# Two-layer block: the filter's spectrum taken at odd half steps of frequency, by parity

### What is the reference?

```python
def hyena_filter_spectra(l, ...):            # l = 256 tokens
    ...                                      # a small sine network, 3 layers
    filt = (hid @ w_out).reshape(l, 2, 2, 512) * decay
    kern = concatenate([filt[:, :, 0], zeros(1, 2, 512), filt[:0:-1, :, 1]])
    return rfft(kern)                        # 512 points, for each of two orders

def long_conv(z, spec):
    return irfft(rfft(z, n=2 * l) * spec, n=2 * l)[:l]

def hyena_mixer(hy, conv_w, conv_b, spec, skip):
    z, g1, g2 = split(short_conv(hy, conv_w, conv_b), 3)
    for n, gate in enumerate((g1, g2)):
        z = gate * (long_conv(z, spec[:, n]) + skip[n] * z)
    return z
```

### Which lines change?

The frequencies are the odd half steps, so that no bin is purely real, and the row of the highest frequency (a fifth product with one output row) is gone. Lags and tokens are ordered evens first, then odds; the second tile of frequencies mirrors the first, so that a tile's sum over even lags plus or minus that over odd lags gives two tiles. TensorE makes 4 matmuls an order in place of 10; ScalarE copies 2 tiles in place of 4 and a row; VectorE makes 4 additions or subtractions out of PSUM, which it did not have. In `multiply` the treatment of row 0 and a copy go. The turns read every second token, and the last gating writes with a stride of two.

```diff
 def spectrum(o):
     pe.wait_ge(S("filter halves"), 2 * (o + 1))
-    for m in range(5):
-        job = ("spec", o, m)
-        if o == 0:
-            ps = take((4, 6, 7)[m % 3], job)
-        else:
-            ps = take((4, 6, 7, 5)[m], job) if m < 4 else dense_bank(job)
-        src = fdif[o] if m in (2, 3) else fsum[o]
-        for jt in range(2):
-            if m < 4:
-                last = mm(ps[:, :], fwd[:, jt, m * P:m * P + P], src[:, jt, :], jt == 0, jt == 1)
-            else:
-                last = mm(ps[0:1, :], fwd[:, jt, T:T + 1], src[:, jt, :], jt == 0, jt == 1)
-        last.then_inc(S("spectrum"), 1)
+    for i, src in enumerate((fsum[o], fsum[o], fdif[o], fdif[o])):
+        jt, c = i % 2, i // 2 * T
+        last = mm(take((4, 5, 6, 7)[i], ("spec", o, i))[:, :], fwd[:, jt, c:c + P], src[:, jt, :])
+        if jt:
+            last.then_inc(S("spectrum"), 1)
...
-                        last = nc.tensor.transpose(ps[:, k * P:k * P + P], hyc[:, 4 * w + k, t * P:t * P + P], ident)
+                        last = nc.tensor.transpose(ps[:, k * P:k * P + P], hyc[:, 4 * w + k, t:T:2], ident)
...
-            def take_spectrum(o):      # ScalarE: five copies
...
+            def keep_odd_lags(o):      # ScalarE, at the same two places
+                for c in range(2):
+                    act.wait_ge(S("spectrum"), 2 * o + c + 1)
+                    empty(A(spec[:, o, 2 * c + 1, :], ps(("spec", o, 2 * c + 1))[:, :], ACT.Copy), ("spec", o, 2 * c + 1))
...
+            def take_spectrum(o):      # VectorE: behind rest_of_h(merged) and behind split_norm(2)
+                for c in range(2):
+                    even, odd = ("spec", o, 2 * c), ("spec", o, 2 * c + 1)
+                    whole, apart = spec[:, o, 2 * c, :], spec[:, o, 2 * c + 1, :]
+                    wait_taken(odd)
+                    X.tensor_tensor(whole, ps(even)[:, :], apart, ALU.add)
+                    if c == 0:
+                        ins = X.tensor_tensor(apart, ps(even)[:, :], apart, ALU.subtract)
+                    else:
+                        ins = X.scalar_tensor_tensor(apart, ps(even)[:, :], -1.0, apart, ALU.mult, ALU.add)
+                    empty(ins, even)
...
-                minus = row0[:, 1:2] if m == 0 else -1.0
-                link(X.scalar_tensor_tensor(ya[:, m, :], cross[:, 0, :], minus, ya[:, m, :], ALU.mult, ALU.add))
-                link(X.tensor_tensor(ya[:, 2 + m, :], ya[:, 2 + m, :], cross[:, 1, :], ALU.add))
-                if m == 0:
-                    X.tensor_copy(ya[0:1, 2, :], cross[0:1, 0, :]).then_inc(S("products"), 1)
-                else:
-                    X.tensor_copy(cross[:, 1, 0:8], cross[:, 0, 0:8]).then_inc(S("products"), 1)
+                X.tensor_tensor(ya[:, m, :], ya[:, m, :], cross[:, 0, :], ALU.subtract)
+                X.tensor_tensor(ya[:, 2 + m, :], ya[:, 2 + m, :], cross[:, 1, :], ALU.add).then_inc(S("products"), 1)
```

More of the change, by code:

```diff
@@ L70, in constants @@
     n = 2 * T
-    s = np.arange(T)[:, None].astype(np.float64)
-    m = np.arange(T)[None, :].astype(np.float64)
-    ang = 2 * np.pi * ((s * m) % n) / n
+    by_parity = np.concatenate([np.arange(0, T, 2), np.arange(1, T, 2)])
+    odd = 2 * np.concatenate([np.arange(P), T - 1 - np.arange(P)]) + 1
+    ang = np.pi * ((by_parity[:, None] * odd[None, :]) % (2 * n)).astype(np.float64) / n
     fwd = np.concatenate([np.cos(ang), np.sin(ang)], 1)
[L75 to L79, removed]
+    inv = 2 * fwd.T / n
     pos = np.arange(T, dtype=np.float32)
@@ L85, in constants @@
     deltas = np.abs(np.linspace(math.log(1e-2) / 1.5, math.log(1e-2) / 0.3, HY, dtype=np.float32))
-    decay = np.exp(-t[:, None] * deltas[None, :])
+    decay = np.exp(-t[:, None] * deltas[None, :])[by_parity]
+    emb = emb[by_parity]
     freq = 500000.0 ** (-np.arange(0, 16, 2, dtype=np.float32) / np.float32(16))
@@ L102, in constants @@
     far[64:, 0, 128:] = FAR
-    row0 = np.ones((P, 2))
+    row0 = np.ones((P, 1))
     row0[0, 0] = 0.0
-    row0[:, 1] = -row0[:, 0]
     def tiles(a):
@@ L1484, in _ @@
                 A(xc[:, 4 * h:4 * h + 4, :], xc[:, 4 * h:4 * h + 4, :], ACT.Sqrt).then_inc(S("input scale"), 1)
-            def take_spectrum(o):
[L1487 to L1492, removed]
-                    else:
-                        wait_taken(("spec", o, 2))
-                        ins = A(spec[0:1, o, 2, :], ps(("spec", o, 4))[0:1, :], ACT.Copy)
-                    empty(ins, ("spec", o, m))
+            def keep_odd_lags(o):
+                for c in range(2):
+                    act.wait_ge(S("spectrum"), 2 * o + c + 1)
+                    empty(A(spec[:, o, 2 * c + 1, :], ps(("spec", o, 2 * c + 1))[:, :], ACT.Copy), ("spec", o, 2 * c + 1))
             for n, gates, c in ((10, gates_a, 8), (8, gates_r, 0)):
@@ L1509, in _ @@
             round_h(merged, "merged", [1 + k // 2 for k in range(KD)])
-            take_spectrum(0)
+            keep_odd_lags(0)
             round_half(LATE + 5)
@@ L1557, in _ @@
             round_h(hT, "normed", [k + 1 for k in range(KD)])
-            take_spectrum(1)
+            keep_odd_lags(1)
             def hy_half(j):
@@ L2002, in _ @@
                 rest_of_h(merged, 2, k)
+            take_spectrum(0)
             def rest_of_x(k):
@@ L2076, in _ @@
             split_norm(2, "norm1_2", 4)
+            take_spectrum(1)
             dve.wait_ge(S("lambda exp"), 2)
@@ L2147, in _ @@
             for o in range(2):
-                for m in range(5):
-                    wait_taken(("spec", o, m))
+                for c in range(2):
+                    wait_taken(("spec", o, 2 * c))
             multiply(0, 0)
@@ L2199, in _ @@
                         dve.wait_ge(S("hy time"), 3 + t)
-                        empty(X.tensor_tensor(hyo[:, 2 * t:2 * t + 2, :], pair(ps(("hy time", 1, t))[:, :]),
-                                              hyo[:, 2 * t:2 * t + 2, :], ALU.mult), ("hy time", 1, t))
+                        by_tokens = hyo[:, 2 * t:2 * t + 2, :].rearrange("p a (i q) -> p a i q", q=2)
+                        empty(X.tensor_tensor(by_tokens, ps(("hy time", 1, t))[:, :].rearrange("p (a q i) -> p a i q", a=2, q=2),
+                                              by_tokens, ALU.mult), ("hy time", 1, t))
                 if a < 7:
```

### What did one profiled run look like?

The page is one execution under the profiler, slowest core; times in us unless marked ns, Lnnn a source line. Parts: engine busy times, 40 slices in busy tenths (PEclk is TensorE's granted clock), DMA queues, the critical chain, the costliest instruction groups (busy, mean ns, idle before and its releaser), DMA issues.

```text
span 1178.1 us, 16678 instructions
## 1 busy us (share of the span) xinstructions
PE 1105.5 (94%) x6707; PEld 787.0 (67%) x6707; DVE 504.5 (43%) x996; ACT 421.9 (36%) x805; POOL 16.6 (1%) x29
## 2 busy tenths in 40 slices
PE   8999999999999999999999998999979897889787
PEld 7999988888999999798678886432323232323232
DVE  4778774895666555576975523010101000100010
ACT  4667667844666444674355402000100000000000
POOL 3000000000000000000000010000000000000000
PEclk9999999999999999999999999999999999989999
DMA  8735333343455677254223787799999999999998
GB/s 233 260 129 193 119 126 132 134 153 131 156 206 151 173 184 193 92 200 158 72 82 133 286 357 285 312 428 428 428 427 428 426 429 428 429 427 428 428 423 299
DMA packets 99237, 309.46 MB, mean 263 GB/s; under 512 B 6304, under 2 KB 41384, under 8 KB 87464
## 3 DMA queue, kind: packets, MB, share of 16 engines
q1 hardware_dynamic: 98424, 307.42, 68.0%
q0 software_dynamic: 496, 1.07, 0.4%
q10 hardware_dynamic: 256, 0.10, 0.1%
HBM read 307.53 MB, written 1.05 MB: 262 GB/s over the span
## 4 chain that ended last, share of the span: by engine, by line
PE 73%; DMA 21%; DVE 2%; SPq 1%; ACT 1%; issue 1%; ACTq 0%; DVEq 0%
PE bank L444 72%; DMA ring<-in_w_up 3%; DMA parts_room<-in_w_up 3%; DMA arena<-in_w_up 3%; DMA arena<-in_w_gate 3%; DMA xh<-in_w_gate 3%; DMA ring<-in_w_down 3%; DMA xh<-in_w_down 1%; DMA arena<-in_filt_w 1%; PE bank L682 0%; SPq L1136 0%; DVE parts L1792 0%; DVE roots_room L1764 0%; SPq L1162 0%; DVE hidden_parts L2005 0%
## 5 line engine op out<-in xcount | busy, mean ns | idle before, releaser
L444 PE MATMUL bank<-parts 128*128 128x256 f32 (+1 forms) x2352 | 300.1, 288 | 1.2 <-issue 1.1
L444 PEld LDWEIGHTS bank<-parts 128*128 128x128 f32 x2352 | 288.4, 191 | 15.2 <-issue 12.0
L1362 ACT ACTIVATE parts<-ring 128x512 fp32r<-128x512 f32 x328 | 203.4, 628 | 227.9 <-PE bank L444 216.7
L1792 DVE TENSOR_TENSOR parts<-ring,parts 128x512 fp32r<-128x512 f32 x328 | 218.7, 689 | 121.2 <-ACT parts L1362 119.4
L444 PE MATMUL bank<-hidden_parts,parts 128*128 128x256 f32 x1024 | 164.9, 283 | 0.0
L444 PE MATMUL bank<-arena 128*32 128x512 f32 (+5 forms) x516 | 147.8, 508 | 9.7 <-DMA arena<-in_w_down 3.2
L444 PEld LDWEIGHTS bank<-hidden_parts,parts 128*128 128x128 f32 x1024 | 141.4, 192 | 0.1
L444 PE MATMUL bank<-arena,roots_room 128*32 128x512 f32 x400 | 125.8, 603 | 14.2 <-DMA ring<-in_w_gate 5.5
L2312 DVE TENSOR_TENSOR sqr<-bank,arena 128x512 f32<-128x512 f32 x8 | 5.2, 686 | 266.3 <-ACT arena L1679 266.3
L444 PEld LDWEIGHTS bank<-arena 128*128 128x128 f32 (+3 forms) x516 | 74.5, 193 | 56.7 <-issue 45.2
L444 PE MATMUL bank<-ring,roots_room 128*32 128x512 f32 x224 | 99.3, 605 | 7.2 <-DMA xh<-in_w_up 3.9
(11 more groups left out here) (308 smaller groups left out, 997.5 us busy)
## 6 DMA issues: line engine op xcount, KB each, us to landing
ring<-in_w_in SPq DMA_DIRECT2D x21, 2048.0 KB, 7.9
arena<-in_w_down SPq DMA_DIRECT2D x12, 2048.0 KB, 37.1
arena<-in_w_gate SPq DMA_DIRECT2D x11, 2048.0 KB, 37.3
arena<-in_w_up SPq DMA_DIRECT2D x10, 2048.0 KB, 37.0
ring<-in_w_ff_in SPq DMA_DIRECT2D x8, 2048.0 KB, 7.9
ring<-in_w_ff_out SPq DMA_DIRECT2D x8, 2048.0 KB, 9.0
parts_room<-in_w_up SPq DMA_DIRECT2D x8, 2048.0 KB, 37.1
ring<-in_w_gate SPq DMA_DIRECT2D x7, 2048.0 KB, 34.2
```

What stands on the lines that cost most here:

```text
L444: return nc.tensor.matmul(o, lhsT=l, rhs=r, start=first, stop=last)
L1362: A(w_part[0][:, p % PIECES], piece_of(n, p), ACT.Copy).then_inc(S("pieces rounded"), 1)
L1792: X.tensor_tensor(w_part[1][:, p % PIECES], piece_of(n, p), w_part[0][:, p % PIECES].bitcast(F32), ALU.subtract).then_inc(S("pieces split" ...
```

### How fast was the old version?

| | before |
|---|---|
| time, median of 3 | 1180.42 us |
| span of the profiled execution | 1178.1 us |
| TensorE busy | 1105.5 us (94%) |
| VectorE busy | 504.5 us (43%) |
| ScalarE busy | 421.9 us (36%) |
| chain that ended last | PE 73%, DMA 21%, DVE 2% |
| DMA rate, first half / slices 27 to 39 | 72 to 260 / 423 to 429 GB/s |

### What was expected?

TensorE was taken to set the pace around both spectra, the experts' transfers to bound the end but shift along. Gains of 4.6 + 1.6 + 0.2 - 0.3 = 6.1 us gave 1174.3 us, range 1171.5 to 1177.8.

### What happened to the run time?

| | before | after |
|---|---|---|
| time, median of 4 runs each, side by side | 1181.18 us | 1174.02 us |
| span of the profiled execution | 1178.1 us | 1171.4 us |
| TensorE busy | 1105.5 us | 1094.0 us |
| VectorE busy | 504.5 us | 507.4 us |
| ScalarE busy | 421.9 us | 418.3 us |

What follows compares the result with a forecast made beforehand.

Steps and rivals of the forecast that it cites:

- Only part of the removed work comes off the end: At both spectra 10.6 us leave TensorE, but each spectrum covers the splitting of the next product's input; 6.1 us gained overall.
- Order 0: First spectrum, before the product on the merged input: that product can begin at about 264.7, 4.6 us earlier.
- Order 1: Second spectrum, before the product on the normed input: 2.5 us at most, some 0.9 given back through VectorE's passes, leaving 1.6.
- The shorter multiply and the strides: The shorter `multiply` adds 0.2 us of gain; strided turns and gating cost perhaps 0.3 us.
- The experts' transfers shift with layer two: After layer two: the experts' transfers bound the end, but start when layer two frees their room, so they shift with it.
- The way to slower: Doubled turns and VectorE's additions ahead of weight rests stall TensorE longer than matmuls saved: some 1184 us; slower by over 0.2%, 0.03.

### Why was the prediction right?

**The main cause.** TensorE sets the pace around both spectra, and six of ten matmuls an order left its stream. Putting six repeated matmuls back at each order brought the time back to that of the kernel before (ratio 1.0004, 0.9992 to 1.0016), so the matmuls are the gain, and the lighter copies on ScalarE, the new passes on VectorE and the shorter `multiply` together make no difference that the timed runs can show. In the traces about 0.8 us of the 6.67 stay with other parts: 0.57 with the row of the highest frequency, 0.24 with the stretch behind the Hyena's first turn.

**Only part of the removed work comes off the end.** The prediction said that 10.6 us leave TensorE and about 6 come off the end, since each spectrum covers the time in which the next product's input is split into rounded parts and rests. 24 instructions of 0.43 us are 10.3 us; TensorE was 6.67 us ahead at the experts. With nearly all the spectrum's matmuls taken out, the next products began no earlier than in the changed kernel (4.24 against 4.25 us behind the first spectrum's start; 50.75 against 50.74 us in the stretch of the second). So the split of the input is the floor, and the change has already reached it.

**Order 0** was priced at 4.6 us: the next product could begin when VectorE's first block of the merged input is there, at the pace of TensorE. Its own figures, 269.42 before and 264.7 after, make that 4.7; the 4.6 is a slip of 0.1. Measured, the product began 4.25 us behind the spectrum's start, where those figures say 4.05, and up to the norm's statistics of layer two the gain is 4.54 us (220.79 to 216.25 us). With six matmuls put back at order 0 alone the same stretch is 4.26 us longer again; the other 0.28 us belongs to the row of the highest frequency, whose two matmuls use a stationary tile of a single column. The prediction priced those like the others.

**Order 1** was priced at 2.5 us less 0.9 for VectorE's passes, which push back the next weights' rests: 1.6 in all. It is 1.89 us (from the norm's statistics to the first turn of the Hyena's channels 52.63 before, 50.74 after). Of the two terms the first was nearly right and the second too large. With the passes moved behind the next weights' rests, the second half of the product began 12.24 us behind the spectrum's first matmul, against 14.62 in the kernel before: 2.39 us less. With the passes where the change has them it began after 12.67 us, and by the end of that half they had cost 0.49 us and not 0.9. The prediction had the moment at which TensorE wants the rests (12.2 us) right and the moment at which they are there (13.1) too late, in the main because VectorE's four passes began every 0.60 us and not every 0.68. The term is real all the same: moved away, the passes made TensorE wait one half later, and the stretch to the first turn was 0.31 us longer than in the changed kernel.

**The shorter multiply and the strides** were put at 0.2 us gained and 0.3 us lost. The stretch from the first turn of the Hyena's channels to the first turn of the attention was 58.28 us and is 58.04: 0.24 us gained, and no run takes the two apart. Eight turns take 1.12 us where they took 1.04, as the records model their ends.

**The experts' transfers shift with layer two**, as predicted: a transfer that began at 784.22 begins at 777.21, and the span ends 6.7 us earlier. Single executions also differ by themselves: the 32 matmuls with which the experts begin took 7.19 us in the execution traced before and 6.03 us in the one after. In the stretch 738 to 742 us the granted clock was 0.65, in the one that answers to it after, 1.00:

```profile
738.00:742.00 4.00, 4.00 (x21) 0.65 0.00 0
```

```profile
732.00:736.00 4.00, 4.00 (x26) 1.00 0.15 22
```

In the executions of the variants the same 32 took 6.04 to 7.71 us, in no order that the matmuls put back explain. That 1.2 us is therefore not counted to the change; the 0.84 us lost in the first 40 us of the traced execution is not either. The sum by stretches, 6.67 us, lies within what the timed runs say (5.8 to 9.0, with 7.4 in the middle), against a forecast of 6.1. The predicted 1174.3 us beside the measured 1174.02 agrees better than the single terms do, and part of that is luck: order 1 was put 0.3 us too low, the strides were put at a cost that is not seen, and the 6.1 us were taken from 1180.42 us, while the kernel before took 1181.18 in the runs side by side with the change.

**The way to slower** that was named, doubled turns and passes that stall TensorE for longer than was saved, did not come: the turns grew by 0.08 us in eight and the passes cost 0.49 us.

### What carries over to other kernels?

Matmuls removed from the stream of the engine that sets the pace are worth their time only down to the moment when the next product's input is ready; read that moment from the engine that prepares it, block by block, and price the removal by it. Once the product starts with a wait on its input, taking out more matmuls gains nothing: here it lost 1.5 us through the clock. A wait's recorded idle time is less than its price: 0.65 us recorded were 0.89 us of matmuls that could be put back for nothing. An added pass on a second engine costs what it delays of the next thing that the first engine waits for, and moving it can move the wait instead of removing it.

### What did the runs show of the hardware?

- A stretch with two matmuls on a single-column stationary tile (four instructions of 20) was 0.28 us longer at order 0 (220.79 against 220.51 us) and 0.29 us at order 1 (52.63 against 52.34) than one with 20 instructions of full tiles. Such an instruction takes a slot of 0.43 us like the others; the loss stands where the tile changes its shape, to one column and back: there the next matmul starts 0.52 us behind the one before, and the second behind the change back after 0.22 us and not 0.12.
- A wait of TensorE costs some 0.2 us more than the idle time that the view records: 0.65 recorded and 0.89 lost at order 0, 0.28 recorded and 0.49 lost at order 1. The idle time is counted from the modelled end of the matmul before (0.59 us behind its start with 512 columns, 0.28 with 256), while without a wait the next one starts after 0.43 or 0.12 us; and behind a wait the second matmul starts 0.19 us after the first and not 0.12.
- With the spectra's matmuls nearly gone, TensorE stood still for 3.73 us, and the granted clock fell to 0.50, which is the level of 1.2 GHz, for the work behind it; it was back at 1.00 from 270 us, and the product lost 1.49 us. A wait of 2.63 us at the second spectrum in the same execution also left 0.50 behind it (486 to 490 us). A wait of 0.65 us at the first place left it at 1.00. The Trainium skill (TensorE: Matmul & The Clock Gate, section "What's actually happening") says that the throttled state is the default and that activity releases it; the 0.50 behind the wait agrees.
